# Forming the low halves of the first token group's weights on VectorE, with GpSimd silent in that phase

**Trace summary.** How to read it: one execution, slowest core, us unless ns; L and a number is a source line. 1 busy time by engine, 2 the same in 40 slices (tenths; PEclk the granted TensorE clock), 3 DMA queues, 4 the chain that set the end, 5 groups by cost and what they waited for, 6 DMA issues and landing times.

```text
span 2389.9 us, 29558 instructions
## 1 busy us (share of the span) xinstructions
PE 2174.2 (91%) x11309; PEld 1887.4 (79%) x11309; DVE 1564.3 (65%) x2123; ACT 830.7 (35%) x1194; POOL 1032.1 (43%) x414
## 2 busy tenths in 40 slices
PE   5799999989999989898998788998999999999996
PEld 5699999889989977686766666776778878888885
DVE  8687677787777878876666778898764154343102
ACT  6433333233333344233423344333333243333121
POOL 4467876667666753232211222233332433233331
PEclk9899999999999999999998999999999999999998
DMA  5432322222222344443653232123221353257333
GB/s 203 152 136 104 124 97 77 85 77 101 79 82 85 137 142 137 105 133 110 153 161 109 91 111 89 55 96 118 101 93 54 131 183 112 84 194 268 134 122 123
DMA packets 167676, 283.56 MB, mean 119 GB/s; under 512 B 43376, under 2 KB 97648, under 8 KB 166768
## 3 DMA queue, kind: packets, MB, share of 16 engines
q1 hardware_dynamic: 167536, 281.67, 35.9%
HBM read 240.05 MB, written 41.56 MB: 118 GB/s over the span
## 4 chain that ended last, share of the span: by engine, by line
PE 53%; DVE 30%; issue 6%; POOL 6%; DMA 3%; ACT 3%; SPq 0%; DVEq 0%; ACTq 0%
PE ps L1186 19%; PE ps L1219 17%; PE ps L1119 9%; POOL w_lo L1072 6%; DVE isc L2019 4%; DVE top L2018 4%; PE ps L1240 4%; DVE w_sum L1743 2%; PE ps L1287 2%; DVE w_raw L1745 2%; DVE isc L2005 2%; DVE conv L1893 2%; PE ps L1092 2%; DMA w_raw<-in_w_in 1%; ACT w_hi L1386 1%
## 5 line engine op out<-in xcount | busy, mean ns | idle before, releaser
L1072 POOL TENSOR_TENSOR w_lo<-w_raw,w_hi 128x1024 fp32r<-128x1024 f32 x338 | 870.9, 2585 | 1238.4 <-ACT w_hi L1386 1238.4
L1119 PE MATMUL ps<-xop,w_hi 128*128 128x320 f32 x3424 | 769.6, 314 | 83.4 <-POOL w_lo L1072 77.8
L1119 PEld LDWEIGHTS ps<-xop,w_hi 128*128 128x128 f32 x3424 | 580.4, 191 | 94.9 <-issue 63.0
L1186 PE MATMUL ps<-act_parts,w_hi 128*128 128x512 f32 x1952 | 636.9, 408 | 5.1 <-POOL w_lo L1072 4.4
L1386 ACT ACTIVATE w_hi<-w_raw 128x1024 fp32r<-128x1024 f32 x338 | 356.3, 1057 | 658.8 <-PE ps L1219 189.5
L1119 PE MATMUL ps<-xop,w_lo 128*128 128x320 f32 x1712 | 534.0, 312 | 0.0
L1186 PEld LDWEIGHTS ps<-act_parts,w_hi 128*128 128x128 f32 x1952 | 373.5, 194 | 92.6 <-issue 8.4
L1186 PE MATMUL ps<-act_parts,w_lo 128*128 128x512 f32 x976 | 392.9, 403 | 0.0
L1219 PE MATMUL ps<-w_hi,act_parts 128*128 128x512 f32 x1024 | 336.0, 397 | 1.6 <-ACTq L1520 1.6
L1119 PEld LDWEIGHTS ps<-xop,w_lo 128*128 128x128 f32 x1712 | 327.0, 191 | 0.0
L1219 PEld LDWEIGHTS ps<-w_hi,act_parts 128*128 128x128 f32 x1024 | 192.8, 188 | 48.3 <-ACTq L1520 2.1
(11 more groups left out here) (191 smaller groups left out, 2268.6 us busy)
## 6 DMA issues: line engine op xcount, KB each, us to landing
w_raw<-in_w_in SPq DMA_DIRECT2D x244, 512.0 KB, 4.6
...
```

Of the source, the lines that this page charges most:

```text
L1072: nc.gpsimd.tensor_tensor(w_lo[:, r], weight_source(h), w_hi[:, r].bitcast(F32), ALU.subtract).then_inc(sem_w_lo, 1)
L1119: last = nc.tensor.matmul(ps[:, bank, 0:HALF_A], wt[:, o % RING, k], xop[:, u, part, k], start=(start and k == 0 and wt is w_hi and part = ...
L1186: last = nc.tensor.matmul(ps[:, bank, 0:T_B], wt[:, r, k % 8], a[:, k], start=(k == 0 and wt is w_hi and a is act_hi), stop=(k == KT - 1 a ...
```

**Old kernel.**

| | us |
|---|---|
| median of 3 executions (lowest to highest) | 2393.53 (2391.69 to 2395.5) |
| the profiled execution | 2391.7 |
| its span in the trace | 2389.9 |
| TensorE busy | 2174.2 (91%) |
| VectorE busy | 1564.3 (65%) |
| GpSimd busy | 1032.1 (43%) |
| ScalarE busy | 830.7 (35%) |
| mean granted TensorE clock | 0.967 of full |

**Task.**

```python
def _project(x, g_pre, w_in):
    h = _rmsnorm(x, g_pre)
    z = jnp.einsum('btd,de->bte', h, w_in)
    q, k, v, ga, qi, ki, wi, bg, cg, hc, gb = jnp.split(z, _offsets(), axis=-1)
...
def _short_conv(bg, cg, hc, prev, w_conv):
    u = cg * hc
    u_pad = jnp.concatenate([prev.astype(u.dtype), u], axis=1)
    conv = w_conv[0] * u_pad[:, 0:t]
    for j in range(1, CONV_WIDTH):
        conv = conv + w_conv[j] * u_pad[:, j:j + t]
    return bg * conv, u_pad[:, -(CONV_WIDTH - 1):]
...
    z = jnp.concatenate([attn * jax.nn.silu(ga), conv * jax.nn.silu(gb)], axis=-1)
```

**Modification.** GpSimd's loop now begins at operand 213: it makes no low half of group A, and waits until VectorE has made all of these. VectorE makes them by a new function `weight_low`, called once per step (p, i) for the operand two ahead, and five times at the start. In its loop, `finish` of a gate pair loses its last multiplication to a new function `gated`, called one step later (i = 1), and the taps stand at i = 2 and not 1. At the start ScalarE scales x22 too, ahead of x21, and VectorE only x11. In pair 0 the token operands s1112 and s2122 are made one and two steps earlier on ScalarE and as listed on VectorE, and the squares of the natural rows (`squares`) later. Nothing of SyncE's or TensorE's order changes. The instructions of the two engines with `w_lo` are as many as before together.

```diff
             pool.sem_inc(sem_const, 1)
-            for o in range(OPS):
+            pool.wait_ge(sem_w_lo, OPS_A)
+            for o in range(OPS_A, OPS):
                 split_low(o)
...
-                raw_block, at, j = {"x21": (x21, 2, 1), "x12": (x12, 3, 0)}[name]
+                raw_block, at, j = {"x22": (x22, 1, 1), "x21": (x21, 2, 1), "x12": (x12, 3, 0)}[name]
                 for c in range(4):
                     act.wait_ge(sem_a_ld[2 * at + c // 2], 16)
                     for k in range(CHUNK * c, CHUNK * (c + 1)):
...
-                if m < 8:
-                    act.wait_ge(sem_x_sc, m + 1)
+                if name == "x11":
+                    act.wait_ge(sem_x_sc, c + 1)
+                elif name == "x22":
+                    act.wait_ge(sem_x_s2, c + 1)
                 else:
                     act.wait_ge(sem_x_sum, m - 7)
                 u, src = {"x11": (3, x11[:, k]), "x22": (1, x22[:, k]), "d21": (2, d21[:, k]), "d12": (0, d12[:, k]),
...
             split_high(0)
-            scale_block("x21")
+            scale_block("x22")
             for c in range(4):
                 operand_high("x22", c)
+            scale_block("x21")
             split_high(1)
             scale_block("x12")
             for c in range(4):
@@ -1654,16 +1658,14 @@
             for p in range(NPAIR):
                 for i in range(PAIR_OPS):
                     split_high(FIRST_OPS + PAIR_OPS * p + i + 2)
-                    if p == 0 and i == 1:
+                    if p == 0 and i == 0:
                         for c in range(4):
                             operand_high("s1112", c)
-                    if p == 0 and i == 4:
+                    if p == 0 and i == 2:
                         for c in range(4):
                             operand_high("s2122", c)
-                    if p == 0 and i in (0, 2, 3, 5):
-                        m = {0: 2, 2: 4, 3: 6, 5: 8}[i]
-                        squares(m)
-                        squares(m + 1)
+                    if p == 0 and i in (0, 1):
+                        squares(2 + i)
                     if (p, i) == (0, 6):
                         root("A")
                     if p and i == 0:
@@ -1671,6 +1673,9 @@
                     if i in (2, 3):
                         pair_out(p, 2 * i - 4)
                         pair_out(p, 2 * i - 3)
+                    if p == 0 and 3 <= i <= 5:
+                        squares(2 * i - 2)
+                        squares(2 * i - 1)
                     if 1 <= p <= 2 and i in (3, 4, 5, 6):
                         squares(10 + 4 * (p - 1) + i - 3)
                     if (p, i) == (3, 3):
@@ -1748,6 +1753,14 @@
                 if i == 6:
...
+            def weight_low(o):
+
+                if o >= OPS_A:
+                    return
+                dve.wait_ge(sem_w_hi, o + 1)
+                r = o % RING
+                low(w_lo[:, r], weight_source(o), w_hi[:, r]).then_inc(sem_w_lo, 1)
+
...
                 if name[0] == "d":
-                    dve.wait_ge(sem_x_s2, c + 1 + 4 * (name == "d12"))
-                    dve.wait_ge(sem_x_sc, c + 1 + 4 * (name == "d12"))
+                    dve.wait_ge(sem_x_s2, c + 5 + 4 * (name == "d12"))
+                    dve.wait_ge(sem_x_sc, c + 1)
...
-            def scaled(name, c):
-
-                block_of, at = {"x11": (x11, 0), "x22": (x22, 1)}[name]
-                dve.wait_ge(sem_a_ld[2 * at + c // 2], 16)
+            def scaled(c):
+
+                dve.wait_ge(sem_a_ld[c // 2], 16)
                 for k in range(CHUNK * c, CHUNK * (c + 1)):
-                    last = nc.vector.tensor_scalar(block_of[:, k], block_of[:, k], g_t[:, k + 8 * at:k + 8 * at + 1], None,
-                                                   ALU.mult)
+                    last = nc.vector.tensor_scalar(x11[:, k], x11[:, k], g_t[:, k:k + 1], None, ALU.mult)
                 last.then_inc(sem_x_sc, 1)
 
             def roots(group):
...
-                    dve.wait_ge(sem_gb_silu, c + 1)
-                    u, ready = RDY[pair_tiles(p)[1]]
-                    nc.vector.tensor_tensor(e0, c_y[:, 0:T_A], e1, ALU.mult).then_inc(sem_ev_rdy[u], 1)
-                    dve.wait_ge(sem_ev_rdy[u], ready)
-                    dve.sem_inc(sem_gb_used, 1)
+            def gated(p):
+
+                c = TILES[pair_tiles(p)[0]][2]
+                dve.wait_ge(sem_gb_silu, c + 1)
+                u, ready = RDY[pair_tiles(p)[1]]
+                nc.vector.tensor_tensor(ev[:, 0], c_y[:, 0:T_A], ev[:, 1], ALU.mult).then_inc(sem_ev_rdy[u], 1)
+                dve.wait_ge(sem_ev_rdy[u], ready)
+                dve.sem_inc(sem_gb_used, 1)
 
...
-                scaled("x11", c)
+                scaled(c)
...
             for c in range(4):
                 operand_low("x11", c)
-            for c in range(4):
-                scaled("x22", c)
+            weight_low(0)
             for c in range(4):
                 operand_low("x22", c)
             for c in range(4):
                 operand_sum("d21", c)
+            weight_low(1)
             for c in range(4):
                 operand_low("d21", c)
             for c in range(4):
                 operand_sum("d12", c)
+            weight_low(2)
             for c in range(4):
                 operand_low("d12", c)
             weight_sum(0, 1)
             for c in range(3):
                 operand_sum("s1122", c)
+            weight_low(3)
             for c in range(4):
                 operand_low("s1122", c)
                 if c == 0:
                     operand_sum("s1122", 3)
+            weight_low(4)
             weight_sum(0, 3)
             for c in range(4):
                 operand_sum("s1112", c)
-            for c in range(4):
-                operand_low("s1112", c)
-            for c in range(4):
-                operand_sum("s2122", c)
             for p in range(NPAIR):
                 for i in range(PAIR_OPS):
+                    o = FIRST_OPS + PAIR_OPS * p + i
                     if p and i == 0:
                         combine(p - 1, 7)
-                        sums_ahead(FIRST_OPS + PAIR_OPS * p + 3)
-                        if p == 1:
-                            root_diagonals("A")
-                        else:
-                            dve.wait_ge(sem_cmb, 8 * p)
-                            finish(p - 1)
                     for j in {3: (0,), 4: (1, 2, 3), 5: (4, 5), 6: (6,)}.get(i, ()):
                         combine(p, j)
-                    if (p and i) or i + 3 >= 4:
-                        sums_ahead(FIRST_OPS + PAIR_OPS * p + i + 3)
-                    if (p, i) == (1, 1):
+                    if o > FIRST_OPS:
+                        sums_ahead(o + 3)
+                    weight_low(o + 2)
+                    if p == 1 and i == 0:
+                        root_diagonals("A")
+                    if p == 1 and i == 1:
                         roots_out("A")
-                        dve.wait_ge(sem_cmb, 8)
-                        finish(0)
-                    if p and i == 1 and TILES[pair_tiles(p - 1)[0]][1] == "cg":
+                    if p and i == (1 if p == 1 else 0):
+                        dve.wait_ge(sem_cmb, 8 * p)
+                        finish(p - 1)
+                    if p and i == 1 and TILES[pair_tiles(p - 1)[0]][1] == "bg":
+                        gated(p - 1)
+                    if p and i == 2 and TILES[pair_tiles(p - 1)[0]][1] == "cg":
                         taps("A", TILES[pair_tiles(p - 1)[0]][2])
-                    if (p, i) == (0, 3):
+                    if (p, i) == (0, 0):
+                        for c in range(4):
+                            operand_low("s1112", c)
+                    if (p, i) == (0, 1):
+                        for c in range(4):
+                            operand_sum("s2122", c)
+                    if (p, i) == (0, 2):
                         for c in range(4):
                             operand_low("s2122", c)
                     if (p, i) == (0, 6):
```

**Effect.** Change in run time: -2.7%.

The changed kernel takes **2327.5 us** (median of four, 2326.0 to 2330.9) against 2393.7 for the kernel before on the same chip: a ratio of 0.9726, 95% interval 0.9709 to 0.9743, 66 us less. The prediction was 2331. The profiled execution's span is 2325.6, 64.3 less than before.

The account below looks back on a forecast made before the run. VectorE and GpSimd excluding each other were taken to bound the conv pairs, TensorE the simple ones. Gains of 50.4 (lows), 6.2 (last pair) and 6 (start) sum to 62.6: 2393.5 − 62.6 = 2331 us, range 2312 to 2350.

Parts of the forecast that it names:

- What bounds it, and the lows: Pairs 2 to 28: VectorE and GpSimd exclude each other; moving 213 low halves to VectorE gives 671.0 against 721.4, −50.4 us.
- odd waits: Pairs 2 to 28: 2.5 us added for occasional TensorE waits, bounds 0 and 16.
- The walk of the worst pair: VectorE's queue followed through a pair with conv input and taps: low of product 3 at 9.1, smallest slack 1.5 us.
- Taps and gate: Convolution pairs: spreading them behind lows 4 and 3 gives 0 alone, but keeps those lows on time; taps first, 1.3 late.
- The start: Up to pair 2: earlier lows, x22 scaled by ScalarE, and diagonals at 89.4 instead of 95.30; −6 us, bounds 0 and −12.
- the root's steps: Start, ahead of the diagonals: five short VectorE steps and the diagonals priced at about 1 us each.
- The last pair: Pair before the second group: about 32 us instead of 38.2, so −6.2, bounds −9 and 0.
- The late low: Last pair: low 6 done at 24.1 us, due at 21.1, so 3 late.
- Everything after: Behind 879.6 us (second group, attention, output): order kept, 0, give or take 5 for the clock.
- A: VectorE's in-order queue adds waits in the 16 conv pairs (26 us), start gains only 3: 2359 us; chance 0.12.
- B: VectorE becomes the bound, its long lengths not coming from GpSimd; slower, about 2437 us; chance 0.04.
- C: A low holds the shared thing 2.4 us on either engine, so nothing moves: 2393 us (2388 to 2398); chance 0.04.

**Why the prediction was right, and where not.**

**What bounds it, and the lows** (−50.4, measured −52.4). The mechanism held at every point that was put to the test: silence of GpSimd gives VectorE one length; the lows cost 1.22 as rows (1.13 start to start); pairs with convolution last as long as others; lows on GpSimd in the new order give all of it back. Of the 2.5 us for odd waits 0.5 came: pairs 2 to 4 together took 3.7 more than 3 × 24.64, against the 3.2 set for their own transposes, and the others nothing. The walk of the worst pair was right to 0.1 us: low 3 at 9.1, smallest slack 1.45 (forecast 1.5). **One sentence was too narrow:** that both engines must read two operands. One read on GpSimd's side does it. It changed no term, as GpSimd had only subtractions there.

**Taps and gate** (0). Consistent with it, though not measured alone, and the price of the other order was 1.6 us per conv input pair where the walk said 1.3.

**The start** (−6, measured −10.0). Pair 0 began at 42.5 (forecast 42.7), pair 1 at 80.5 (81.7). I had the diagonals at 89.4 and they came at 87.07, 2.3 earlier, though pair 1 was only 1.2 early. The step that failed is the price of the root's steps, "about 1 each": five short steps take 1.1 together (84.92 to 85.99) and the diagonals 0.94. Against that, the sum left out what VectorE does in between, one low, two short steps and an addition, 1.8 us (80.83 to 82.64). The other 1.8 us lie behind the diagonals and had no term at all. VectorE's and TensorE's timelines there, before:

```profile
92.15 3.10 DVE L1808 TENSOR_SCALAR gbc<-ident,stat 128x128 f32<-128x128 f32 x5
...
97.46 0.88 PE L1119 MATMUL ps<-xop,w_hi 128*128 128x320 f32 x2
```

and of the changed kernel:

```profile
86.08 0.94 DVE L1819 TENSOR_SCALAR gbc<-ident,stat 128x128 f32<-128x128 f32 x5
...
88.21 0.54 PE L1120 MATMUL ps<-xop,w_hi 128*128 128x320 f32 x2
```

TensorE had stood still for 8.34 us in front of the transposes in the kernel before and not at all now. Product (1,1) started 2.16 us behind the first transpose before and 1.14 now, and from its start to the next product it took 4.40 us before and 3.61 now: 1.0 and 0.8 us. Before, the granted clock was 0.50 from 95.3 to 98.0; now it was 1.00 from 87.1 on. The 3.10 is the exclusion again: a GpSimd low ran from 92.24 to 94.58. ScalarE's scaling of x22, which I counted among the reasons, gave nothing.

**The last pair** (−6.2, measured −8.1). The late low is there (it ends 24.0 us into the pair, forecast 24.1; wait 2.54, forecast 3). The step that failed comes behind it: the forecast had GpSimd hold up VectorE's six subtractions of 128x512 and took 6.4 us for them; it was the other way round. They took 3.70, their length alone, and GpSimd's first three lows 11.08 instead of 7.2.

**Everything after** (0 give or take 5, measured +6.2). "Keeps its order" was right and 0 was not. 2.0 us lie between B's first product and the first index head: 21.9 us against 19.9, from `finish` at 5.84 beside GpSimd (4.19 before) and the side chain behind it. In the kernels with the mask's place as it was, the head came 19.2 to 19.9 us behind that product where `finish` took 3.8 to 4.2 (five kernels, the one before among them), and 21.7 to 21.9 where it took 5.8 to 6.0 (three). With two lows more on VectorE `finish` ended in between (4.9 us behind that product, against 3.4 and 5.7), and the head came 20.9 behind. The other 4.2 lie behind the head, where nothing differs: this stretch took 1490.4 us before, 1494.6 in the changed kernel, and between 1488 and 1499 in the other runs. Only one profiled execution was shorter there than that of the kernel before, so this part says nothing of the change.

**The total** (−62.6, measured −66.2 in the medians, −64.3 between the two profiled executions) came closer than its parts, and that is luck: the three terms ahead of everything after gained 7.9 us more than forecast, and everything after gave 6.2 back.

The rivals: A (an in-order queue gives half back) asked for waits in each conv pair, and there were none; its mechanism is what the run with taps first shows, at 13 us. B and C are excluded by the lows' 1.22 and the sums' one length in group A. C's rule, from the section "Optimizing Scalar/DVE Operations" of the Trainium skill's page "Perfetto Trace Analysis", that work moved between these two engines might not help, would have left the time at 2393. It is right that they share, and the move paid all the same, since the time for which the shared thing is taken went from 2.4 us per low to 1.22.
